# A later load of the first down-weights, a rounding moved past a stage boundary, a norm moved into the expert choice, and slot comparisons on GpSimd

## What was changed

Four edits. (1) In the second layer the load of the first expert's down-weights is issued from the expert stage, when the second block's rows are in (`s_xb[1]`), instead of from the routing stage. (2) The last quarter of the first expert's up-weights is rounded at the beginning of the expert stage, behind the loads of token lists on ScalarE, instead of at the end of the routing stage. (3) In both layers VectorE normalizes the last tile between the first and the second pick of the choice of the pair of tiles before it, instead of after that choice. (4) In both layers the slot comparisons of all tiles but the last four run on GpSimd, after the slots of an earlier pair are sent; VectorE keeps those of the last four.

```diff
+    s_ohp = sem("slots_of_first_pool")
...
             if last:
                 sp.wait_ge(s_xb[0], 16)
-            sp.dma_start(w2, s["a"]["w2"][layer, 0][:, 0:4 if last else 2]).then_inc(s["first_w2"], 16)
             if not last:
+                sp.dma_start(w2, s["a"]["w2"][layer, 0][:, 0:2]).then_inc(s["first_w2"], 16)
                 sp.dma_start(w2_second, s["a"]["w2"][layer, 0][:, 2:4]).then_inc(s["first_w2"], 16)
...
             def list_tokens(t):
-                pe.wait_ge(s_oh, t + 1)
+                pe.wait_ge(s_ohp, min(t + 1, NQ - 4))
+                if t >= NQ - 4:
+                    pe.wait_ge(s_oh, t + 5 - NQ)
...
-            for q in range(not last, 4):
+            for q in range(not last, 4 - last):
                 round_first(q)
             copy_first()
-            act.wait_ge(s_fhi, 4)
+            act.wait_ge(s_fhi, 4 - last)
...
-            def choose(p):
+            def choose(p, js=(0, 1)):
                 to = OH[p % 2]
-                for j in range(2):
+                for j in js:
...
+                if js[-1] == 0:
+                    return
...
-                if i % 2 and i >= 3:
+                if i == NQ - 1:
+                    choose(i // 2 - 1, (0,))
+                    norm(i)
+                    choose(i // 2 - 1, (1,))
+                elif i % 2 and i >= 3:
                     choose(i // 2 - 1)
-                if i == NQ - 1:
-                    norm(i)
...
                 if i == NQ:
-                    for t in range(NQ - 2):
+                    for t in range(NQ - 4, NQ - 2):
                         mark_slots(t)
...
+                if i == NQ - 2:
+                    for t in range(NQ - 4):
+                        pool.tensor_scalar(onehot[:, t], slots, key[:, t:t + 1], None, ALU.is_equal).then_inc(s_ohp, 1)
...
             if last:
+                sp.wait_ge(s_xb[1], 16)
+                sp.dma_start(w2[:, 0], s["a"]["w2"][layer, 0]).then_inc(s["first_w2"], 16)
                 for h in range(2):
                     sp.dma_start(g2[h], s["gain_rows"][3:4, h * 512:(h + 1) * 512].broadcast_to([P, DE])).then_inc(s_g2, 16)
...
             if last:
+                b, at = slot_of(0), slice(3 * PK, 4 * PK)
+                act.activation(whi[:, b, at], w13[:, b, at], ACT.Copy).then_inc(s_whi, 1)
                 for i in range(2):
...
-            dve.sem_inc(s_whi, PIECES)
+            dve.sem_inc(s_whi, PIECES - last)
             dve.sem_inc(s_split, 1)
             for i in range(1, PIECES):
                 b, at = slot_of(0), slice(i * PK, (i + 1) * PK)
                 dve.wait_ge(s_w13[b][i], 16)
+                if i == PIECES - 1:
+                    dve.wait_ge(s_whi, PIECES)
                 dve.tensor_tensor(wlo[:, b, at], w13[:, b, at], whi[:, b, at].bitcast(F32), ALU.subtract)\
```

## What the kernel has to compute

```python
def route(h, router_w, router_b):
    s = jax.nn.sigmoid((h @ router_w).astype(jnp.float32))
    sb = s + router_b.astype(jnp.float32)
    gscore = lax.top_k(sb.reshape(n, N_GROUPS, EXPERTS_PER_GROUP), 2)[0].sum(-1)
    _, gidx = lax.top_k(gscore, TOPK_GROUPS)
    ...
    _, eidx = lax.top_k(jnp.where(emask, sb, -jnp.inf), TOP_K)
    w = jnp.take_along_axis(s, eidx, axis=-1)
    w = w / jnp.sum(w, axis=-1, keepdims=True)
    return eidx, w

def expert_block(args):          # blocks of 128 slots, one expert each
    xblk, e = args
    return (jax.nn.silu(xblk @ w1[e]) * (xblk @ w3[e])) @ w2[e]

# in each of DEPTH = 2 layers
x = x + g1 * merge_branches(...)                      # ends with merged @ w_o
h2 = modulate(rmsnorm(x, norm2_g[l]), sh2, sc2)
y = moe_ffn(h2, router_w, router_b, w1[l], w3[l], w2[l])   # 16 experts, top 2
x = x + g2 * y
```

## Baseline

| | |
|---|---|
| time, median of 3 runs | 3103.33 us (3100.3 to 3105.53) |
| profiled execution, its time | 3100.88 us |
| its span in the trace | 3099.0 us |
| TensorE matmul busy | 2985.1 us (96%) |
| VectorE / ScalarE / GpSimd busy | 1783.6 / 925.0 / 965.7 us |
| granted TensorE clock, mean of the span | 0.985 |
| last routing stage of the second layer | about 2590 to 2634 us of the span |
| second layer's experts | about 2634 us to the end |

### Profiler output for the unedited kernel

How to read it: one execution, slowest core, us unless ns; L and a number is a source line. 1 busy time by engine, 2 the same in 40 slices (tenths; PEclk the granted TensorE clock), 3 DMA queues, 4 the chain that set the end, 5 groups by cost and what they waited for, 6 DMA issues and landing times. The chain is left out here.

```text
span 3099.0 us, 46882 instructions
## 1 busy us (share of the span) xinstructions
PE 2985.1 (96%) x15966; PEld 2394.6 (77%) x15967; DVE 1783.6 (58%) x2592; ACT 925.0 (30%) x1761; POOL 965.7 (31%) x631
## 2 busy tenths in 40 slices
PE   8999899999999999999998999899999998999998
PEld 6888788888888777777776888788888877666665
DVE  5473377858853577545573766365133257899540
ACT  4221365121212332232222432265122133222222
POOL 0140000002212236656673033000012213578664
PEclk9999999999999989999999999999999998999999
DMA  6122342434425448767786512252111145989753
GB/s 270 58 89 86 103 133 85 154 101 143 148 96 193 142 159 276 233 203 246 246 312 199 209 74 87 78 148 67 51 43 58 54 170 174 362 329 375 238 169 82
DMA packets 164392, 499.05 MB, mean 161 GB/s; under 512 B 30744, under 2 KB 83320, under 8 KB 139512
## 3 DMA queue, kind: packets, MB, share of 16 engines
q1 hardware_dynamic: 118168, 393.08, 34.5%
q0 software_dynamic: 17568, 59.82, 8.5%
q10 hardware_dynamic: 28512, 44.23, 4.5%
HBM read 420.96 MB, written 76.44 MB: 161 GB/s over the span
## 5 line engine op out<-in xcount | busy, mean ns | idle before, releaser
L224 PE MATMUL wide<-part,part 128*128 128x512 f32 (+2 forms) x2400 | 951.1, 396 | 13.8 <-DVEq L2775 5.9
L226 PE MATMUL wide<-part,part 128*128 128x512 f32 (+2 forms) x2400 | 927.7, 387 | 0.0
L225 PE MATMUL wide<-part,part 128*128 128x512 f32 (+2 forms) x2400 | 927.4, 386 | 0.0
L224 PEld LDWEIGHTS wide<-part,part 128*128 128x128 f32 x2400 | 452.8, 189 | 117.6 <-issue 17.7
L226 PEld LDWEIGHTS wide<-part,part 128*128 128x128 f32 x2400 | 452.4, 188 | 92.5
L225 PEld LDWEIGHTS wide<-part,part 128*128 128x128 f32 x2400 | 453.2, 189 | 89.4 <-issue 5.0
L224 PE MATMUL bank<-part,part 128*128 128x512 f32 (+1 forms) x964 | 350.1, 363 | 3.6 <-DVE part L3322 2.0
L2213 POOL TENSOR_TENSOR place<-place,place 128x512 f32 (+3 forms) x80 | 123.4, 1543 | 700.7 <-DVE place L2160 700.7
L3301 DVE TENSOR_TENSOR part<-place,part 128x2048 fp32r<-128x2048 f32 x118 | 339.2, 2875 | 4.0
L226 PE MATMUL bank<-part,part 128*128 128x512 f32 (+1 forms) x964 | 338.6, 351 | 0.0
L225 PE MATMUL bank<-part,part 128*128 128x512 f32 (+1 forms) x964 | 338.2, 351 | 0.0
(11 more groups left out here) (332 smaller groups left out, 3958.2 us busy)
## 6 DMA issues: line engine op xcount, KB each, us to landing
place<-in_w SPq DMA_DIRECT2D x148, 1024.0 KB, 8.0
place<-in_w SPq DMA_DIRECT2D x22, 2048.0 KB, 12.4
place<-in_ada_w ACTq DMA_DIRECT2D x72, 512.0 KB, 4.1
place<-in_w_gates SPq DMA_DIRECT2D x32, 640.0 KB, 4.1
place<-in_bias SPq DMA_DIRECT2D x96, 192.0 KB, 3.4
place<-in_w_gates SPq DMA_DIRECT2D x16, 768.0 KB
place<-in_w_rows SPq DMA_DIRECT2D x5, 2048.0 KB, 8.1
h_rows<-place SPq DMA_DIRECT2D x18, 512.0 KB, 2.9
```

The lines of the kernel that those rows point to most:

```text
L224: pe.matmul(out, left[0], right[0], start=first, stop=False)
L225: pe.matmul(out, left[0], right[1], start=False, stop=False)
L226: return pe.matmul(out, left[1], right[0], start=False, stop=last)
```

## Expected

TensorE was taken to bound the kernel where the change acts, apart from the turn into the second layer's experts. Gain 5.7 us less loss 2.8 us gave 2.9 us less, 3100.5 us; range 3095.5 to 3105.0.

## Measured

Change in run time: +0.19%.

The changed kernel took 3105.82 us (median; 3098.78 to 3109.06), the kernel before 3100.33 us in the same comparison. The ratio is 1.0019 with a 95% interval of 1.0012 to 1.0025: 3.7 to 7.8 us slower. The forecast was 2.9 us faster.

The account below looks back on a forecast made before the run.

Parts of the forecast that it names:

- The moved norm: Last tile's norm, both layers: choice ends after the norm's four passes, so TensorE's turn starts about 0.4 us later a layer.
- two waits: TensorE's waits at the second layer's experts: 5.3 us for the second block's rows, 1.7 us for the experts' start.
- The comparisons on GpSimd: Slot comparisons in both layers: on GpSimd they meet VectorE's norm, estimated to cost 1.0 us a layer.
- The load of the down-weights behind the second block's rows: Second layer's experts: moved behind the gather, the 2 MB load frees the queue, winning 4.5 of the 5.3 us wait.
- The moved rounding: Start of second layer's experts: first block's rows copied about 1.8 us earlier, winning 1.2 of 1.7 us, hidden under TensorE's product.
- the strongest way to slower: GpSimd holds up VectorE 3 us a layer, late down-weights delay the third expert's weights: 3110 us; chance of slower 0.08.
- the step that the sum held to cost 0.8 us: The last tile's norm moved into the choice, in both layers: TensorE's turn about 0.4 us later in each.

## Review

### Why the prediction was wrong

The forecast was 2.9 us faster, 5.7 us of gain less 2.8 us of loss. The kernel became 5.5 us slower in the medians (ratio 1.0019, 1.0012 to 1.0025). The main cause of the slowdown is the norm of the last tile, moved into the choice of the two experts: TensorE ranks that choice before it turns the tile, so the choice now holds up the whole turn, half of which used to run under the norm. That edit alone made the kernel before 3.4 us slower (1.0011, 1.0002 to 1.0020), and its undoing took the changed kernel back to 1.0002 (0.9992 to 1.0012).

Two steps of the forecast failed. The moved norm was priced at 0.4 us a layer and cost 1.70 between two scores. And 5.7 us were counted as gained because two waits would shrink: they shrank, but with the norm put back the other three edits left the kernel 0.6 us above the kernel before (2.5 below to 3.7 above).

- **The moved norm, forecast at 0.4 us a layer: the mechanism was right, the size was wrong.** The prediction saw that TensorE ranks the choice before it turns (transposes) the last tile. It took the late start of the turn as the cost. But before, the turn was split: four turns ran from 2609.12 to 2610.24 us under the norm of the tile's second half, and only four (1.11 us) followed that norm. After, TensorE waits 1.66 us for the choice's sum, ranks, and then makes all eight turns in 1.95 us. From the scores of the last pair but one (ScalarE's pass over their logits) to those of the last pair it is 18.64 us with this edit alone instead of 16.94, 1.70 us more in each layer, and 18.85 and 18.69 us in the changed kernel. With the last tile turned before the ranking, the changed kernel needed 16.35 and 16.19 us and was faster than the kernel before (0.9990, 0.9981 to 0.9999). The Trainium skill, in "TensorE: Matmul & The Clock Gate", section "The mechanism", says of matmuls "strict FIFO, no reordering"; the trace agrees, since the turn of rows that were ready at 2609 to 2610.3 us starts at 2612.50, behind the ranking.
- **The comparisons on GpSimd, forecast at 1.0 us a layer: too high.** An add of VectorE's norm beside them took 1.27 us instead of 1.23, and with the norm put back the interval between scores grew by 0.04 and 0.05 us (16.98 and 16.99 us). Beside the moved norm it is 0.05 to 0.2 us. The 2.54 us add that served as the price stood beside a 1024-wide subtraction of GpSimd (1089.74 to 1092.14 us), not beside short comparisons. The Trainium skill, in "SBUF — State Buffer", section "Who interferes with whom", has a VectorE operation with two inputs in SBUF contend with a GpSimd operation that reads SBUF. The 2.54 us add agrees with it. Beside the comparisons, which read SBUF too, the trace does not show it: the add lost 0.04 us.
- **The load of the down-weights behind the second block's rows, forecast at 4.5 us: won and given back.** The wait for the rows did fall, from 5.3 to 1.5 us. At the first block's turn of its gated rows the changed kernel is 2.7 us ahead, counted from the last scores (43.08 us against 45.80). At the second block's it is 2.3 us behind (67.21 against 64.94), and at the fourth it is where the kernel before is (105.42 against 105.22). The load filled a stretch in which the queues had room: without it they moved 1.8 MB less in 13 us. It now travels when they are full, and the third expert's weights reach VectorE 6.8 us later in the trace, 3.9 us later counted from the last scores. SyncE's wait for its landing is not the reason: without that wait the weights came as late (24.1 us behind the down-weights' issue, 24.0 with it). That the same bytes simply queue later is what the traces speak for; no run isolated it. The forecast named this as a risk and took nothing off for it.
- **The moved rounding, forecast at 1.2 us and hidden under TensorE's product: half right.** With the norm put back, the experts' first product starts 19.31 us after the last scores instead of 20.47, about the 1.2 us forecast. In the changed kernel it is 19.23 us, but that is not the rounding's doing alone: with only the norm moved, and both roundings where they were, it is 19.17 us. There the two roundings start when their weights are in, at 2628.18 us (2628.12 before), so they end 15.1 us after the later scores instead of 17.4. Beside the moved norm the moved rounding thus brought nothing at this place. And the rounding was not hidden. ScalarE reaches it only behind the token lists, at 2642.43 us; VectorE's split of that quarter waited 3.74 us for it; ScalarE's later roundings and copies were moved back behind it, and TensorE stood 2.6 us for the second block's low parts. With the late down-weights alone, where the rows came as early but the rounding stayed, that wait is absent: ScalarE copied the rows from 2647.09 us on, in the changed kernel from 2649.75.
- **The range.** It ended at 3105.0 us; the strongest way to slower was looked for in GpSimd and the late weights, not in the step that the sum held to cost 0.8 us. The sum stood on three runs of the kernel before, 3103.33 us; in the 21 runs compared it took 3100.33. (2.9 us less than 3103.33 is 3100.4, not 3100.5.)

What stays open is part of the size. The changed kernel's trace shows 1.9 and 1.75 us lost between scores in the two layers and 0.2 us in the second layer's experts up to the fourth block, 3.9 us in all. That is inside the interval (3.7 to 7.8 us) but under its middle. The same sum gives 2.1 us for the norm moved alone (3.4 measured), -0.1 us with the norm put back (0.6) and -0.5 us with the last tile turned before the ranking (-3.1): the order of the measured times, not their size. The rounding alone and the comparisons alone were not run.

### What to carry to other kernels

When work moves on one engine, follow its result into the other engine's program order. An earlier result is worth nothing behind an instruction that waits for the later one, and an overlap that the old order had (half a tile turned under the norm of the other half) can be lost with it; price the end of the consumer, not its start. A shorter wait is a gain only if nothing else was about to become the limit there. A load moved out of a stretch where queues have room into one where they are full is paid in the next loads: follow the gain to the stage where both kernels keep the same pace before counting it. Compare two traces by the distance between fixed instructions, since absolute times in them differ by earlier parts of the run, and follow that distance past the changed stage: 1.3 of the 1.70 us that the moved norm lost in the second layer were back in the experts.

### What the runs showed of the hardware

The same program took different times in one place. In the first layer's experts, from the first to the second block's turn of gated rows, it was 18.6 us in the kernel before and 24.0 us in the kernel with only the late down-weights, whose first layer is the same program. So the 22.1 us of the changed kernel there, which one trace sets 3.5 us above the kernel before, is not put down to the change. VectorE and GpSimd subtract beside each other there. A 2048-wide subtraction of VectorE took 6.93 us at 1177.82 us in the kernel before, where the mean of its line is 2.88 us, and in the changed kernel a 512-wide product of GpSimd took 3.31 us at 1181.59 us, where the kernel before had 1.50. That these are the cause is not shown.
